# A decoder trunk on one core: which engine forms the low halves of five projection tiles

## What was changed

The keys of the five tiles of group B leave the set `ON_GPSIMD`; the chunks of the output projection stay in it. Everything that asks `low_half(c)` follows: GpSimd skips the five chunks, VectorE no longer skips them in `split`, and TensorE and the load queue wait on the semaphore of VectorE's low halves for them. VectorE forms the five at the places where its `split` calls reach their chunk numbers: hg0 and hg1 during the recurrence, dq0, hg2 and dq1 in the attention's maps 0, 1 and 2, where ScalarE's `split` for the same chunk stands too.

```diff
@@ -166,7 +166,7 @@
 CHUNK = {key: n for n, key in enumerate(CHUNKS)}
 NCHUNKS = len(CHUNKS)
 EVERY = [(layer, key) for layer in range(DEPTH) for key in CHUNKS]
-ON_GPSIMD = {(tile,) for tile in GROUP_OF["B"]} | {key for key in CHUNKS if key[0].startswith("wout")}
+ON_GPSIMD = {key for key in CHUNKS if key[0].startswith("wout")}
 
 
 def low_half(c):
```

## The program it belongs to

```python
x = x + 0.5 * swiglu(rms_norm(x, ffn1_norm), ffn1_w_gate, ffn1_w_up, ffn1_w_down)
z = rms_norm(x, mix_norm) @ w_in              # nq, ck, cv, sk, sv, wk, wv, ng, dq, dk, dv, hq, hf, hi, hg
o_nsa = nsa_attention(...)                    # 6 heads: compressed, selected and windowed keys
o_d = diff_attention(dq, dk, dv, lam, bias)   # 4 heads: softmax - lam * softmax
o_h = rms_norm(hgrn2_scan(...)) * silu(hg)    # 6 heads of a gated recurrence
x = x + concat(o_nsa, o_d, o_h) @ w_out
x = x + 0.5 * swiglu(rms_norm(x, ffn2_norm), ffn2_w_gate, ffn2_w_up, ffn2_w_down)
x = x + sigmoid(rms_norm(x, ple_norm) @ w_g) * rms_norm(p[i] @ w_p, post_norm)
```

## Baseline

| what | before |
|---|---|
| median of three runs | 2266.33 us |
| profiled execution, its own time / its span | 2266.42 / 2264.6 us |
| PE (TensorE) busy | 2225.9 us, 98% |
| DVE (VectorE) busy | 1196.2 us, 53% |
| ACT (ScalarE) busy | 895.4 us, 40% |
| POOL (GpSimd) busy | 155.3 us, 7% |
| L1477, low half on VectorE, 338 instructions | mean 1204 ns |
| L500, low half on GpSimd, the ten of 128x1024 | 24.0 us, mean 2410 ns |
| granted TensorE clock, 580 to 587 us (first layer) | 0.55 |
| granted TensorE clock, 1701 to 1708 and 1708 to 1715 us (second layer) | 1.00 and 1.00 |

### Its profile

The page is one execution under the profiler, slowest core; times in us unless marked ns, Lnnn a source line. Parts: engine busy times, 40 slices in busy tenths (PEclk is TensorE's granted clock), DMA queues, the critical chain, the costliest instruction groups (busy, mean ns, idle before and its releaser), DMA issues. The chain is left out here.

```text
span 2264.6 us, 28786 instructions
## 1 busy us (share of the span) xinstructions
PE 2225.9 (98%) x11400; PEld 1762.8 (78%) x11400; DVE 1196.2 (53%) x1965; ACT 895.4 (40%) x1478; POOL 155.3 (7%) x155
## 2 busy tenths in 40 slices
PE   8999999999999999999999999999999999999999
PEld 6888888876657888888878888878766578888887
DVE  6444434577685444433664444346776854444336
ACT  5222223545574322222552322235566642232234
POOL 0000000033112000000000000000431110000000
PEclk9999999999999999999999999999999999999999
DMA  5433334322103332333223333343121123333332
GB/s 184 137 101 94 95 95 145 125 62 71 47 29 93 99 97 93 99 104 99 93 92 102 93 94 94 102 148 116 57 90 30 36 88 109 97 93 107 93 98 84
DMA packets 68991, 214.38 MB, mean 95 GB/s; under 512 B 8143, under 2 KB 15311, under 8 KB 68858
## 3 DMA queue, kind: packets, MB, share of 16 engines
q1 hardware_dynamic: 59344, 189.27, 27.4%
q10 hardware_dynamic: 9514, 23.27, 3.1%
HBM read 208.30 MB, written 5.40 MB: 94 GB/s over the span
## 5 line engine op out<-in xcount | busy, mean ns | idle before, releaser
L525 PE MATMUL main<-xh,wh 128*128 128x512 f32 x1896 | 755.3, 398 | 5.7 <-DVE wl L1477 2.8
L526 PE MATMUL main<-xl,wh 128*128 128x512 f32 x1896 | 739.6, 390 | 0.0
L527 PE MATMUL main<-xh,wl 128*128 128x512 f32 x1896 | 739.5, 390 | 0.0
L1477 DVE TENSOR_TENSOR wl<-raw,wh 128x1024 fp32r<-128x1024 f32 (+2 forms) x338 | 406.8, 1204 | 350.9 <-ACT wh L983 349.6
L983 ACT ACTIVATE wh<-raw 128x1024 fp32r<-128x1024 f32 (+3 forms) x372 | 378.0, 1017 | 494.7 <-PE main L527 467.4
L525 PEld LDWEIGHTS main<-xh,wh 128*128 128x128 f32 x1896 | 356.5, 188 | 107.1 <-issue 26.2
L526 PEld LDWEIGHTS main<-xl,wh 128*128 128x128 f32 x1896 | 356.6, 188 | 75.3 <-issue 4.3
L527 PEld LDWEIGHTS main<-xh,wl 128*128 128x128 f32 x1896 | 356.5, 188 | 75.2
L525 PE MATMUL main<-ffh,wh 128*128 128x512 f32 x704 | 273.9, 389 | 0.0
L526 PE MATMUL main<-ffl,wh 128*128 128x512 f32 x704 | 273.9, 389 | 0.0
L527 PE MATMUL main<-ffh,wl 128*128 128x512 f32 x704 | 273.9, 389 | 0.0
(11 more groups left out here) (246 smaller groups left out, 2059.5 us busy)
## 6 DMA issues: line engine op xcount, KB each, us to landing
raw<-in_ffn_gate SPq DMA_DIRECT2D x88, 512.0 KB, 3.6
raw<-in_ffn_up SPq DMA_DIRECT2D x88, 512.0 KB, 3.6
raw<-in_ffn_down SPq DMA_DIRECT2D x64, 448.0 KB, 3.3
raw<-in_w_in_t SPq DMA_DIRECT2D x40, 512.0 KB, 3.6
raw<-in_ffn_down SPq DMA_DIRECT2D x32, 512.0 KB, 3.5
raw<-in_wout SPq DMA_DIRECT2D x24, 384.0 KB, 3.2
w<-in_cmp_w ACTq DMA_DIRECT2D x16, 512.0 KB, 4.4
raw<-in_ple_gate SPq DMA_DIRECT2D x16, 512.0 KB, 3.4
```

Source lines behind the costliest of these rows:

```text
L525: nc.tensor.matmul(out, lh, rh, start=start, stop=False, **kw)
L526: nc.tensor.matmul(out, lh, rl, start=False, stop=False, **kw)
L527: return nc.tensor.matmul(out, ll, rh, start=False, stop=stop, **kw)
L1477: nc.vector.tensor_tensor(wl[:, c % SLOTS, 0:n], raw[:, c % SLOTS, 0:n], wh[:, c % SLOTS, 0:n], ALU.subtract).then_inc(*tick("weights_lo", ...
```

## Measured

Change in run time: +0.21%.

The kernel took 2270.45 us (median of 17 runs, 2269.4 to 2272.59) against 2265.59 us for the kernel before (17 runs beside it, 2263.52 to 2266.87): a ratio of 1.0021, with a 95% interval of 1.0015 to 1.0028. It is slower by 4.86 us. The profiled execution has a span of 2268.6 us, 4.0 us more than before.

The account below looks back on a forecast made before the run. The prediction took TensorE (98% busy) to bound the kernel, so only its waits count: 2.5 - 0.9 + 0.9 = 2.5 us a layer, 5 us in two, giving 2271.5 us (0.23% slower), range 2264 to 2278.

Parts of the forecast that it names:

- longer wait for the logits: Attention's first maps: dq0's subtraction holds up the next map's logits on VectorE, so TensorE's 1.8 us wait grows by 2.5 us.
- copies that come sooner: Attention, next map: 2.1 us gained and 1.2 added on VectorE, so TensorE's 2.5 us wait for copies shrinks by 0.9.
- copies that come later: Attention, the map after that: dq1's subtraction precedes copies that gate scores on VectorE, about 0.9 us lost.
- the stretch that GpSimd gave them: Attention: without GpSimd's subtraction beside them, VectorE's eight scalings and scalar_tensor_tensor should each lose about 2.1 us.
- the tiles hg0 and hg1: Recurrence: forming these two tiles' low halves on VectorE should cost nothing.
- The clock, left open at 3 us either way: TensorE's granted clock, 0.55 for 7 us in layer one and 1.00 in layer two, may move the time 3 us either way.
- The opposite case: Freed stretches outweigh late logits and layer one's clock fall disappears: about 2261 us; chance of faster by over 0.2%: 0.13.

## Afterwards

### Why the forecast of 2271.5 us came out right

The main cause: with the low half of the weight tile dq0 on VectorE, its subtraction stands in that engine's program ahead of the logits of attention's second map (a map is one round of logits, exponentials and scaled probabilities), and its input, the high half, is not yet made. VectorE stood idle 4.1 us, the logits came 4.9 us late, and TensorE, which needs the accumulator banks that the logits free, waited 4.1 us for them in the second layer instead of 1.8. With that one subtraction placed behind the logits, and all else left as changed, the kernel took 2263.0 us instead of 2270.5 (2265.6 before the change); of this difference of 7.4 us, 5.2 lie in TensorE's waits and 1.7 in its clock.

The forecast added, for each of the two layers, 2.5 us of longer wait for the logits, took off 0.9 for copies that come sooner and put on 0.9 for copies that come later. Step by step:

- That the wait for the logits would grow by 2.5 us a layer: right. In the second layer it grew from 1.78 to 2.06 + 2.07 = 4.13 us, by 2.35. In the first only 2.76 us appear as waiting, since TensorE ran its transposes in that gap at half clock (1.06 us for a group of four instead of 0.60), which hides about 1.4 us.
- That VectorE's instructions lose the stretch that GpSimd gave them: right, from 4.56 to 2.46 us for the eight scalings and from 2.83 to 0.74 for the scalar_tensor_tensor. With dq0 alone put back on GpSimd the scalings took 4.56 us again.
- That TensorE's wait for VectorE's copies of probabilities, one map on, shrinks by 0.9 us: right, from 2.52 to 1.55. That the map after it loses about 0.9: right, 0.79.
- That the tiles hg0 and hg1, whose low halves are formed in the recurrence, cost nothing: this step failed. VectorE forms hg0's low half ahead of the masked copies of scores that TensorE needs, these come later, and TensorE waits 0.68 and 0.67 us there. With these two tiles alone on VectorE the same wait came, 0.7 us a layer; the time was 2265.4 us against 2265.75, for less was lost to the clock.
- The clock, left open at 3 us either way: it lost 3.4 us in the first layer before and 1.7 us in each layer after. That the two are equal is luck; by it the waits show in full.

The forecast sum was 5 us; the waits in the traces add up to 4.3 us and the medians differ by 4.9. The nearness is in part luck too: the waits that the forecast named come to 2.9 us (2.2 in the second layer, 0.8 in the first, where slowed matmuls hide some 1.4), and the 1.35 us of hg0, which it put at nothing, make up for most of what is missing. The forecast of the cause was right, and that of the size is a sum of errors that cancel in part.

The opposite case, freed instructions outweighing the late logits, is shown only in small part by the kernel with the subtraction behind the logits. It is 0.1% faster than before (ratio 0.999, interval 0.9981 to 0.9999), but of these 2.7 us the waits give 1.0 and the clock 1.7.

### What to carry to other kernels

Work that nobody waits for on a slow engine is not free to move to a faster one: what matters is where it lands in that engine's order, and whether its inputs are ready there. An instruction that must wait for its input holds up all that stands behind it, here 4.1 us for a 1.2 us subtraction; look up when the input is made, and place the instruction behind the work that others wait for. When two engines slow each other down, compare the same instruction with and without the other engine's beside it: that difference is the gain that the move can bring.

### What the runs showed of the hardware

- A GpSimd subtraction with operands in SBUF lengthened VectorE instructions that read SBUF, and of two such instructions the one that began second was held. VectorE's scalar_tensor_tensor took 2.83 us when it began at 575.07, behind a GpSimd subtraction (first line below), and 0.74 us when it began 0.2 us ahead, in which case GpSimd's took 2.73 us (2.4 us on the mean). Copies out of PSUM beside another such subtraction (second and third line) kept their time, 1.02 us for two. All three lines are from the kernel before:

```profile
574.99 2.36 POOL L500 TENSOR_TENSOR wl<-raw,wh 128x1024 fp32r<-128x1024 f32 x1 [6.83 <-ACT wh L983]
594.53 2.37 POOL L500 TENSOR_TENSOR wl<-raw,wh 128x1024 fp32r<-128x1024 f32 x1 [17.18 <-ACT wh L983]
594.53 1.02 DVE L1897 COPY probsT<-side 128x384 f32<-128x384 f32 x2 [0.51 <-PE side L827]
```

  The Trainium skill, page "SBUF — State Buffer", section "Who interferes with whom", says that a VectorE instruction with two SBUF inputs contends with a GpSimd instruction that reads SBUF, that one in a mode that uses two ports contends with GpSimd too, and that the order of issue decides who is blocked. For the scalar_tensor_tensor, which has two such inputs, the traces agree (2.83 us second, 0.74 us first); in which mode the eight scalings ran (4.56 us beside GpSimd, 2.46 us without it), no trace shows.
- TensorE's granted clock fell to half (1.2 of 2.4 GHz) after it had waited 1.8 us up to 569.9 and 2.5 us up to 578.5 in the first layer of the kernel before, but with the same two waits it did not fall in the second layer. In the attention of the six kernels profiled it fell in the first layer alone (one), in the second alone (two), in both (two) and in neither (one), and the loss, estimated from the stretches, ran from 0 to 5.1 us, as much as the change itself. It differs between runs of one kernel too: with dq0's subtraction behind the logits eight runs took 2262.1 to 2263.6 us at a mean granted clock of 0.999 or 1.000, and three took 2265.2 to 2265.6 us at 0.998. A difference of 0.2% in this kernel can be read only with the clock's stretches beside the waits.
